# Narrow products in two 64-column halves, and one norm step moved to VectorE, in a hybrid attention, SSM and MoE layer

**Trace summary.** One profiled execution on the slowest core, in us unless ns is written; L12 is line 12 of the kernel. 1 busy time (PEld: TensorE's weight loads), 2 busy tenths in 40 slices (PEclk: granted clock), 3 DMA queues, 4 the chain that ended last, 5 costly groups with the idle time before them and its releaser, 6 DMA issues.

```text
span 971.8 us, 14270 instructions
## 1 busy us (share of the span) xinstructions
PE 885.0 (91%) x4978; PEld 501.0 (52%) x4978; DVE 303.7 (31%) x810; ACT 177.7 (18%) x400; POOL 168.6 (17%) x264
## 2 busy tenths in 40 slices
PE   8999999999999999999978889888888888887884
PEld 3445875554444444445845555555555555544431
DVE  5990766751111111134751111111111111111126
ACT  1222158750000000100111111111111111111121
POOL 3010023430000000000022222223222322222212
PEclk9999999999999999999999999999999999999988
DMA  8342934029222220081689999999999999999964
GB/s 316 73 86 96 130 26 163 1 98 427 86 78 81 80 83 31 35 360 43 246 353 422 418 420 423 422 419 420 420 423 420 423 422 422 424 422 424 424 243 176
DMA packets 44282, 254.59 MB, mean 262 GB/s; under 512 B 14975, under 2 KB 15519, under 8 KB 27828
## 3 DMA queue, kind: packets, MB, share of 16 engines
q1 hardware_dynamic: 32134, 243.21, 63.2%
q0 software_dynamic: 10240, 9.65, 3.9%
q10 hardware_dynamic: 1872, 1.24, 0.8%
HBM read 257.47 MB, written 21.30 MB: 287 GB/s over the span
## 4 chain that ended last, share of the span: by engine, by line
PE 70%; SPq 16%; DMA 4%; issue 4%; DVE 4%; ACT 1%; POOLq 0%; POOL 0%; DVEq 0%; ACTq 0%
PE ps L677 20%; PE ps L816 12%; SPq L360 7%; PE ps L836 7%; PE ps L454 6%; SPq L353 6%; PE ps L713 6%; DMA reg_bo<-experts 4%; PE ps L446 3%; PE ps L634 2%; PE ps L590 2%; PE ps L803 2%; PE ps L612 2%; PE ps L516 2%; SPq L416 1%
## 5 line engine op out<-in xcount | busy, mean ns | idle before, releaser
L1577 DVE TENSOR_TENSOR small<-reg_u,ps 128x128 f32<-128x128 f32 x62 | 17.8, 288 | 333.5 <-ACT reg_u L1076 333.5
L816 PE MATMUL ps<-arena,reg_a 128*64 128x256 f32 x1024 | 117.0, 379 | 4.9 <-DMA arena<-experts 3.0
L677 PE MATMUL ps<-xT,arena 128*128 128x512 f32 x256 | 111.2, 592 | 0.0
L816 PEld LDWEIGHTS ps<-arena,reg_a 128*64 128x64 f32 x1024 | 86.6, 137 | 42.2 <-issue 20.4
L1720 POOL DMA_INDIRECT ye_scratch<-reg_bo,reg_u x62 | 62.9, 1014 | 224.9 <-ACT reg_bo L1083 221.4
L677 PEld LDWEIGHTS ps<-xT,arena 128*128 128x128 f32 x256 | 48.6, 190 | 61.2 <-issue 61.2
L836 PE MATMUL ps<-arena,small 128*64 128x512 f32 x256 | 62.0, 601 | 13.9 <-issue 9.9
L1083 ACT COPY reg_bo<-ps 128x512 f32<-128x512 f32 x62 | 36.3, 586 | 207.7 <-PE ps L836 207.7
L677 PE MATMUL ps<-reg_u,arena 128*128 128x512 f32 x128 | 57.5, 592 | 0.0
L713 PE MATMUL ps<-reg_a,reg_bo 128*128 128x512 f32 x128 | 55.8, 593 | 0.0
L454 PE MATMUL ps<-xT,reg_bo 128*128 128x512 f32 x128 | 55.7, 595 | 0.0
(11 more groups left out here) (285 smaller groups left out, 1155.2 us busy)
## 6 DMA issues: line engine op xcount, KB each, us to landing
arena<-experts SPq DMA_DIRECT2D x32, 2048.0 KB, 32.0
arena<-experts SPq DMA_DIRECT2D x32, 1024.0 KB, 31.1
reg_bo<-experts SPq DMA_DIRECT2D x8, 2048.0 KB, 34.3
reg_a<-experts SPq DMA_DIRECT2D x8, 2048.0 KB, 35.0
arena<-mid_w SPq DMA_DIRECT2D x8, 1792.0 KB, 7.2
xT<-experts SPq DMA_DIRECT2D x7, 2048.0 KB, 33.3
x<-experts SPq DMA_DIRECT2D x7, 2048.0 KB, 32.4
reg_bo<-experts SPq DMA_DIRECT2D x8, 1024.0 KB, 33.3
```

The source lines that it names most:

```text
L677: m = pe.matmul(ps[bank][:, :], w[:, (o + c) * P:(o + c + 1) * P], rhs[:, c, :], start=(c == 0), stop=(c == nk - 1))
L816: m = pe.matmul(ps[2 + c % 2][64 * h:64 * h + 64, 0:DE], xgT[:, x, BLK * (c % 2):BLK * (c % 2 + 1)], gates[k][:, x * 512 + h * DE:x * 512 ...
```

**Old kernel.**

| what | before |
|---|---|
| median of three runs (range) | 974.11 us (973.2 to 977.66) |
| the profiled execution: time, span | 973.58 us, 971.8 us |
| TensorE busy, granted clock over the span | 885.0 us (91%), 0.992 |
| weight loads busy, overlapping TensorE | 501.0 us (52%) |
| VectorE, ScalarE, GpSimd busy | 303.7, 177.7, 168.6 us |
| HBM read and written | 257.47 and 21.30 MB |
| chain of waits: TensorE, SyncE's queue, DMA | 70%, 16%, 4% |

**Computes.**

```python
# compress: 31 overlapping blocks of 32 tokens, for keys and for values
hid = jax.nn.gelu(blk @ cmp_w1[i] + cmp_b1[i])        # 2048 -> 128
kc  = hid @ cmp_w2[i] + cmp_b2[i]
...
# router: 8 group logits and 64 expert logits per token
g_logits = xt @ w_rg + b_rg
e_logits = xt @ w_re + b_re                           # of the best group, the best two
order = argsort(expert of each token); counts = bincount(...)
row_tok = tokens sorted by expert, padded to blocks
...
hb = silu(xb @ w_gate[e]) * (xb @ w_up[e]);  yb = hb @ w_down[e]
x  = layer_norm(ALPHA * x + sum_k w_k * yb_k, ln2_g, ln2_b)
```

**Patch.** Four groups of products, each with 128 stationary columns, are written as two products of 64 stationary columns whose results go to the two partition halves of the same bank. The third tile's last norm step goes from ScalarE and GpSimd to VectorE. TensorE's wait for the last expert's results moves behind the broadcast of the norm's rows and the residual of tile 2. In full:

```diff
--- before.py
+++ after.py
@@ -524,8 +524,9 @@
                     k = R_W1 + 2 * i + r
                     pe.wait_ge(s_ring[k % 4], 16 * (k // 4 + 1))
                     for q in range(8):
-                        m = pe.matmul(ps[4 + i][:, 0:NB2], ring[:, k % 4, q * P:(q + 1) * P],
-                                      blk2[:, i, 8 * r + q, :], start=(r == 0 and q == 0), stop=(r == 1 and q == 7))
+                        for h in range(2):
+                            m = pe.matmul(ps[4 + i][64 * h:64 * h + 64, 0:NB2], ring[:, k % 4, q * P + 64 * h:q * P + 64 * h + 64],
+                                          blk2[:, i, 8 * r + q, :], start=(r == 0 and q == 0), stop=(r == 1 and q == 7))
                 m.then_inc(s_hid, 1)
 
             def ssm_out(b):
@@ -730,8 +731,9 @@
                         pe.wait_ge(s_xte, 2 * t + 1)
                     elif c == 4:
                         pe.wait_ge(s_xte, 2 * t + 2)
-                    m = pe.matmul(ps[2 * t][:, 0:RC + 24], xtr[:, t % 2, c, :], rw[:, c * RC:c * RC + RC + 24],
-                                  start=(c == 0), stop=(c == KC - 1))
+                    for h in range(2):
+                        m = pe.matmul(ps[2 * t][64 * h:64 * h + 64, 0:RC + 24], xtr[:, t % 2, c, 64 * h:64 * h + 64],
+                                      rw[:, c * RC:c * RC + RC + 24], start=(c == 0), stop=(c == KC - 1))
                 m.then_inc(s_lgm, 1)
 
             def idle_products(n):
@@ -740,8 +742,9 @@
 
             def ranks(t, lo, hi):
                 for q in range(lo, hi):
-                    m = pe.matmul(ps[RANK_BANK[t]][:, 0:NE], ones if q < t else tril, both[:, q, :],
-                                  start=(q == 0), stop=(q == t))
+                    for h in range(2):
+                        m = pe.matmul(ps[RANK_BANK[t]][64 * h:64 * h + 64, 0:NE], (ones if q < t else tril)[:, 64 * h:64 * h + 64],
+                                      both[:, q, :], start=(q == 0), stop=(q == t))
                 return m
 
             def counts(lo, hi):
@@ -848,7 +851,9 @@
             gate_up(0, 0)
             pe.wait_ge(s_slot, 1)
             for q in range(8):
-                m = pe.matmul(ps[7][:, 0:TBL], hot_slot[:, q, :], hot_blk[:, q, :], start=(q == 0), stop=(q == 7))
+                for h in range(2):
+                    m = pe.matmul(ps[7][64 * h:64 * h + 64, 0:TBL], hot_slot[:, q, 64 * h:64 * h + 64], hot_blk[:, q, :],
+                                  start=(q == 0), stop=(q == 7))
             m.then_inc(s_tbl, 1)
             pe.wait_ge(s_base, 2)
             pe.matmul(ps[5][0:1, 128:128 + TBW], ones[0:NE, 0:1], ind[0:NE, 0:TBW], start=True, stop=True).then_inc(s_ids, 1)
@@ -884,7 +889,6 @@
                 m.then_inc(s_sum, 1)
 
             pe.wait_ge(s_diag, 1)
-            pe.wait_ge(s_ye, extra + FORCED)
             pe.wait_ge(s_zero, 5)
             pe.wait_ge(s_lr, 48)
             for n in range(4):
@@ -893,6 +897,7 @@
             m.then_inc(s_bct, 1)
             pe.wait_ge(s_row2, 16)
             residual(2)
+            pe.wait_ge(s_ye, extra + FORCED)
             residual(3)
             pe.wait_ge(s_bce, 2 + 4)
             residual(1)
@@ -1103,7 +1108,7 @@
             for t in range(TT):
                 act.wait_ge(s_var, TT + t + 1)
                 act.activation(lnst[:, 32 + t:33 + t], lnst[:, 8 * t + 1:8 * t + 2], ACT.Sqrt).then_inc(s_std, 1)
-                if t < TT - 1:
+                if t < 2:
                     act.wait_ge(s_inv, 2 * NW + t + 1)
                     act.mul(yt[:, t, 1, :], yt[:, t, 0, :], lnst[:, 36 + t:37 + t]).then_inc(s_bce, 1)
 
@@ -1630,13 +1635,13 @@
                     put(dve.scalar_tensor_tensor(yt[:, t, 0, h * 512:(h + 1) * 512], halves[h][:, :], lnst[:, 8 * t:8 * t + 1],
                                                  ln2g[:, h * 512:(h + 1) * 512], ALU.subtract, ALU.mult))
                 dve.wait_ge(s_std, TT + t + 1)
-                if t < TT - 1:
+                if t < 2:
                     dve.wait_ge(s_dve, n_dve[0])
                     dve.reciprocal(lnst[:, 36 + t:37 + t], lnst[:, 32 + t:33 + t]).then_inc(s_inv, 1)
                 else:
                     put(dve.reciprocal(lnst[:, 36 + t:37 + t], lnst[:, 32 + t:33 + t]))
                     dve.wait_ge(s_dve, n_dve[0])
-                    dve.wait_ge(s_ln2, TT - 1)
+                    dve.wait_ge(s_ln2, t)
                     dve.scalar_tensor_tensor(yt[:, t, 1, :], yt[:, t, 0, :], lnst[:, 36 + t:37 + t], ln2b, ALU.mult, ALU.add).then_inc(s_ln2, 1)
 
             weighted(0, [yt[:, 0, 0, :], yt[:, 0, 1, :]])
@@ -1738,7 +1743,7 @@
             turned = pool.value_load(ids[0:1, MAXB + 2:MAXB + 3], min_val=16, max_val=8 * MAXB)
             pool.wait_ge(s_g, turned + 16)
             pool.nop().then_inc(s_gst, 1)
-            for t in range(TT - 1):
+            for t in range(2):
                 pool.wait_ge(s_bce, 2 + 4 + t + 1)
                 pool.tensor_tensor(yt[:, t, 1, :], yt[:, t, 1, :], ln2b, ALU.add).then_inc(s_ln2, 1)
 
```

**Effect.** Run time stayed within half a per cent, down by 0.27%.

The changed kernel takes 972.48 us (median of 10 runs, 971.18 to 972.77) against 974.68 us for the kernel before (10 runs beside it). The ratio is 0.9973, with a 95% interval of 0.9961 to 0.9984: about 2.6 us less, half of what was forecast. The profiled execution took 972.77 us, with a span of 971.0 us. They are not the quotients of the two medians, and differences in us are worked out from them.

The account below looks back on a forecast made before the run. Four places each had their own bound: TensorE on the chain in compress layer and router, then the weight stream at 420 GB/s, then the tail. 3.2 + 2.1 - 0.5 = 4.8 us, rounded to 5: 969.0 us, range 966.3 to 972.6.

Parts of the forecast that it names:

- The compress layer in halves: Compress MLP's first layer, 7.09 us on the chain of waits: twice the records at 31 ns take 4.0 us, saving 3.2 us.
- The router in halves: Logits, ranks and tables between 436 and 486 us, chain nearly all TensorE: shorter products give about 2.1 us.
- An earlier table moves the whole weight stream: Expert weights from about 510 us: the stream restarts after a bubble the table chain ends, so the gain survives.
- The tail loses: End of kernel: VectorE takes over 1.28 us of third-tile work, delaying the last tile about 1.4 us; net 0.5 us lost.
- The earlier bias broadcast: In the tail, on TensorE: gives back at most 0.4 us.
- The strongest rival: Half-width weight loads save nothing, only the tail's loss is left: 975 us; no chance of its own, slower got 0.04.

**Why the prediction held in direction and missed by half.**

The main cause of the small gain: the compress layer's halves lost 2.1 us where 3.2 us were to be saved, since TensorE ran out of instructions behind them and stood for 4.57 us. What gain there is comes from the tail, which gave 4.2 us where a loss of 0.5 us was forecast. So the direction came out right by luck: the term that was to carry it had the wrong sign, and so had the term against it. Step by step:

- **The compress layer in halves: twice the records at 31 ns each, so 3.2 us go, and nothing else takes their place.** The product's own time was right (7.3 to 4.0 us of busy time); that nothing would take the place of what it saved was the step that failed. With that layer alone halved the kernel took 1.0022 times as long as before (1.0007 to 1.0037). The layer's instructions doubled and were used up in half the time: 256 records of weight loads and products in 3.9 us instead of 128 in 7.1 us. TensorE then stood for 4.57 us in the middle of a group of equal products, and its clock was granted at half for 6.8 us. The trace has a queue for instructions, with packets of 16,384 bytes that come, on average, once per 258 of TensorE's records (23 intervals up to 599 us); the one that TensorE lacked ran from 125.36 to 127.18 us, and TensorE went on at 129.13 us. The proof is a kernel that only adds 28 tiny products where TensorE waits at the start anyhow, so that every block border stands 112 instructions earlier in the code: the block came at 110.57 us, the stall and the half clock were gone, the merge stage began at 214.19 us and not at 218.97 us, and the time fell to 0.9930 of the kernel before (0.9917 to 0.9943). From the compress layer's start to the merge stage this kernel took 96.23 us, the kernel before 99.36 us: without the stall the 3.2 us are nearly all there. The Trainium skill, "Runtime: NRT & Kernel Launch", section "Instruction fetch mechanics", says that an engine's instruction buffer is refilled in blocks of 16 KiB, 256 instructions, and that the cost of crossing a border is mostly hidden. The trace agrees on the blocks; at this border the crossing was not hidden, with 4.57 us. Why the packet came so late is read from the trace and not tested by itself, and the time of its request is not in the trace: from 118 to 125 us the DMA queues carried 1,752 packets, 1,116 of them under 512 bytes, while in the kernel with the moved borders it was 242 packets, 25 of them that small, from 107 us to its block's start at 110.57 us. The kernel before fetched under a like load, at 124.32 us, but its full-width product, slower and with half the instructions, reached the 1,473rd record only at 135.02 us, after the block had come.

- **The router in halves gives about 2.1 us.** Mis-sized. TensorE's busy time fell by the forecast 1.7 us for the logits (7.8 to 6.1 us, 48 ns a record; the 42 ns a record that the forecast worked with would have made it 2.4 us, so its sum was off there), and by 0.8 us and not 1.5 us for the ranks (2.8 to 2.0 us). But the stretch from the merge stage to the tables fell only by 0.45 us, and with the router's products alone halved the time was 0.9992 of the kernel before (0.9980 to 1.0004). The chain of waits had shown TensorE almost without a gap there, and was read as bound by TensorE; but VectorE's norm of the fourth tile and its expert picks ran right beside it, and became the chain as soon as TensorE was shorter. The rank products' 0.5 us of idle time behind VectorE in the profile after says the same. The table product itself went from 2.02 to 1.45 us in the changed kernel, but its time also depends on the clock: where the clock fell to half while it ran, it took 1.94 us with the router's products alone halved, and 3.06 us at full width with the compress layer alone halved.

- **An earlier table moves the whole weight stream, and the gain survives.** Right. From the start of the table product to the last expert product it is 442.68 us before, 442.64 us after and 442.59 us in the kernel with the moved borders; whatever came early or late in front arrived at the end. In one profile it is longer, 443.70 us: the kernel with the compress layer alone halved, whose table product took the 3.06 us.

- **The tail loses: VectorE delays the last tile, net 0.5 us.** The step that failed is what ends the program. VectorE's delay came, and was larger than forecast: from the last expert product to the moment that SyncE saw the last store landed it is 31.27 us before and 32.35 us after, 1.1 us more. The earlier bias broadcast, put at up to 0.4 us, gave nothing: GpSimd's second add ended 23.78 us behind the last expert product before and 23.96 us after. But before the change the last store was not the end: GpSimd's closing drain lasts 8.75 us from its last operation, and ended 4.7 us behind the stores. With the third add taken from GpSimd the drain starts earlier, and drain and stores now end within 0.4 us of each other. With the tail's part alone the kernel took 0.9957 of the time before (0.9942 to 0.9971), 4.2 us less, of which the profiles' tails show 3.3 us (36.18 to 32.88); the interval reaches down to 2.8 us, and the rest stays open. One copy of a single column, put last on GpSimd in the changed kernel, cost 5.8 us and moved the drain's end with it. The chain of waits, which begins at the last operation with a tile, could not show this: it ended at VectorE's norm step, 7.6 us before the span's end, and that gap was there to be read.

- **The strongest rival: half-width loads save nothing because twice the instructions cost as much to issue, 975 us.** The rival named the right resource, TensorE's instructions, but at the wrong place: issuing them was cheap (31 ns a record), fetching them was not (a stop of 4.57 us).

The sum of the parts by their ratios is -0.43% (tail), +0.22% (compress layer) and -0.08% (router), together -0.29%; the whole change measured -0.27%.

**What to carry to other kernels.**

Splitting a product doubles its instructions and spends them faster, so count the instructions of the stage behind it and see in the trace when the next block of 256 is fetched and how full the DMA queues are then; an unexplained "issue" gap inside a group of equal products is the sign of it. Here 28 tiny products placed earlier took 4.2 us off the changed kernel, more than the 3.2 us that the split was to save. Compare the end of the last operation with the end of the span: a gap of several microseconds means that something other than the last store ends the program, and an engine with a long closing drain should be given its last work early. A stage whose chain is all on one engine is bound by that engine only up to the slack of the next one; look at how close the second engine runs before taking the whole saving.

**What was not expected of the hardware.**

- GpSimd's closing drain ended 8.74 to 8.75 us after its last operation in all eight profiles, whether that operation was an add of 2.35 us or a copy of 0.18 us. What it does in that time stays open.
- TensorE stopped behind the same instruction, its 1,473rd record in the trace, in all four profiles with the halved compress layer and the old block borders (the changed kernel twice, the layer alone, the late copy), for 4.57, 3.83, 5.12 and 5.30 us; where 112 instructions were put ahead it did not stop there.
- TensorE's clock was granted at half for 6.83 us from 1.1 to 1.4 us before the end of each of these four stops; in the changed kernel the 29 records left of a group of products took 6.10 us there, where all 32 take 3.84 us at the full clock.
